# Three edits to the order of work at the norms of a two-layer hybrid decoder: the second half's row spread, the next panel's low part, and the copy of a row

## The chip, the cores and the metric

The kernel runs on one core of one Trainium2 chip, as one launch. The metric is the device time of that launch in microseconds (us). The engines named below are TensorE (PE; its weight loads are PEld), VectorE (DVE), ScalarE (ACT), GpSimd (POOL) and the queue of SyncE (SP), which issues the DMAs. Each engine runs its own instructions in order, and they wait for each other through semaphores.

## The reference, cut to what matters

One inference step of a two-layer decoder over 512 prompt tokens and 8 single-token samples, 520 columns in all, with a model width of 1024:

```python
for l in range(DEPTH):                                   # DEPTH = 2
    if l == N_A: kv_rows = shared_kv(x, kv_norm, w_kv, b_f)
    h = rmsnorm(x, norm_mix_pre[l]);  z = h @ w_in[l]
    ...                                                  # S5 in layer 0, attention in layer 1, memory attention in both
    o = concat([seq_out, mem_out]) @ w_out[l]
    x = x + rmsnorm(o, norm_mix_post[l])
    f = conv_ffn(rmsnorm(x, norm_ffn_pre[l]), w_up[l], conv_w[l], conv_b[l], w_down[l], conv_prev[l])
    x = x + rmsnorm(f, norm_ffn_post[l])
# rmsnorm(x, g) = x * rsqrt(mean(x*x, -1) + EPS) * g
```

The change concerns the places where `x = x + rmsnorm(...)` is followed at once by the norm and the first product of the next part: from w_out to w_up in layer 0, from w_down of layer 0 to w_in of layer 1, and from w_out to w_up in layer 1. The fourth such sum, at the very end, has no product behind it.

## The kernel before, in words

Activations lie transposed: 128 rows of features by 520 columns of tokens, 8 such tiles of features (KD = 8), and the columns are treated in two halves of 264 and 256 (`HALF`). A weight matrix is taken in panels of 128 output features, two slots in turn (`raw`, `w_hi`, `w_lo`, panel q in slot q % 2). Each product is made of three matmuls, high weight by high activation, high by low and low by high, so a weight panel and every activation tile is split into a high part (made by ACT) and a low part (made by DVE or POOL, source minus high part).

At one of the three norms, the engines work off four hand-written orders that run beside each other. Tiles are counted 0 to 15 here: 0 to 7 are the features of the first half of the columns, 8 to 15 those of the second.

DVE, in `post_norm` (from L1877): it reads the last two panels of the product before, makes the reciprocal of the first half's root (`reciprocal_cols(0)`), waits for the row that PE spreads over all partitions (`row_spread`), and goes through a loop over i. Step i scales tile i by the row (L1899), adds tile i-1 to the residual (L1908), and makes the low part of tile i-2 (`split_lo`, L1323). Into that loop other work is set at fixed steps: at i = 6 the low part of the second weight panel (`lo(PH[ph][2] + 9)`, L1255), at i = 7, ahead of the scaling, the reciprocal of the second half (`reciprocal_cols(1)`, L1281), at i = 8, ahead of the scaling, the wait for the second half's row, and at i = 13 the reciprocal of the first half of the next norm.

ACT, in `post` (L2729): for each tile the high part (`split_hi`, L2382) and the square (L2736). At fixed tiles it also makes the high part of the second weight panel (`HI_NEXT` = 4, L2310), the root of the second half (`ROOT_1` = 5, L2364), the high part of the third panel (`HI_THIRD` = 8, L2322), the root of the next norm's first half (`ROOT_PRE` = 11), and at `ROWS_PRE` = 14, behind tile 14's square and ahead of tile 15's high part, the copy of the next norm's first row into `rstd` (`copy_row`, L2370). Behind the loop come the next norm's second root and second copy.

PE, in `first_pair` (L3034): the first two panels of the next product, interleaved. `block(0, s)` is the first panel's three matmuls for tile s, issued as soon as DVE has made that tile's low part (`x_split`). `block(1, s - LAG)` is the second panel's, five tiles behind (`LAG` = 5), so that the first of them stands at s = 5. `ready(1)` in front of it waits for the second panel's low part. Sums of squares (L2987, L3099) and row spreads (`spread_row`, L3000, eight matmuls each) stand at fixed steps. The spread of the second half's row waits for the reciprocal, and before the change stands behind both blocks of s = 5:

```python
elif s == LAG:
    ready(1)
if s >= LAG:
    block(1, s - LAG)
...
x_split(s)
block(0, s)
...
if s == LAG:
    spread_row(before, 1)
```

SP loads a slot's next weight panel once the low part of the panel in it is made (`lo_made`). POOL makes the low parts of the later panels (L988) and has none in these stretches.

Behind the first pair the product goes on with L2914, where panel q waits until panel q-2 has been read from the accumulators. That first read, by DVE (L1991 and L1992 at the two w_up, L2110 and L2112 at w_in), needs the next norm's two rows in `rstd`.

Of the kernel before, what the change touches and what calls it, by code (L numbers as in the profile page):

```python
# [24 lines left out]
ALU = mybir.AluOpType  # L25
# [7 lines left out]
HALF = ((0, 264), (264, NT))  # L33
D = 1024
KD = D // P
# [27 lines left out]
class Own:  # L63
# [11 lines left out]
    def tell(self, ins, sem, value):  # L75

        ins.then_inc(sem, 1)
        self.last = (sem, value)
# [131 lines left out]
LAST_READ = 4  # L210
ACT_CHUNKS = 4
KV_HI = 4
RECIP_1, ROOT_1, HI_NEXT, ROOT_PRE, RECIP_PRE, ROWS_PRE, HI_THIRD = 7, 5, 4, 11, 13, 14, 8
LO_NEXT, LAST_READ_END = 6, 5
LAG, SPUN = 5, (0, 0, 0, 2, 2)
K_FIRST = (2, 3)
READ_SIXTH = 2
# [102 lines left out]
def program(nc, I, O):  # L320
# [4 lines left out]
    with ctx:  # L325
# [242 lines left out]
        def s_(name):  # L568
            if name not in S:
                S[name] = sem(name)  # L570
            return S[name]
# [48 lines left out]
        def stat_row(job):  # L620

            o = big[2 * (PH["down11"][2] % 2)] if job == ("ms", "d1", 1) else bank(job)
            return o[:, ROW:ROW + HALF[job[2]][1] - HALF[job[2]][0]]

        def gain(name, k, l=0):
            c = OFF[name] + (l * KD if name not in ("kv", "dskip", "bglu") else 0) + k
            return gains[:, c:c + 1]
# [601 lines left out]
        def _(dve):  # L1229
# [46 lines left out]
            def reciprocal_cols(n):  # L1276

                root, recip = stat_cols_at(ncol[0], n)
                ncol[0] += 1
                dve.wait_ge(s_("root_cols"), ncol[0])  # L1280
                tell(V.reciprocal(recip, root), s_("rstd_ready"), 3 + ncol[0])  # L1281
# [595 lines left out]
            def post_norm(ph, add, name, l, stat_name, nxt, nl):  # L1877

                stats, done = f"{stat_name[0]}{l}", npost[0] * 2 * KD
                read_half(ph, 6, 0, add)  # L1880
                read_half(ph, 7, 0, add)
                sync()
                if nxt is not None:
                    lo_first(PH[ph][2] + 8)
                last_read = LAST_READ if nxt is not None else LAST_READ_END
                reciprocal_cols(0)
                first = ncol[0]
                row_spread(first)
                steps = [k for _, k in by_half()]
                npost[0] += 1  # L1890
                for i in range(2 * KD + 2):
                    if i == (RECIP_1 if nxt is not None else KD):
                        reciprocal_cols(1)
                    if i == KD:
                        row_spread(first + 1)
                    if i < 2 * KD:
                        n, k = steps[i]
                        c = slice(*HALF[n])
                        tell(V.scalar_tensor_tensor(y[:, k, c], y[:, k, c], gain(name, k, l),  # L1899
                                                    stat_row(("ms", stats, n)), ALU.mult, ALU.mult),  # L1900
                             s_("y_scaled"), done + i + 1)
                    if 1 <= i <= 2 * KD:
                        n, k = steps[i - 1]
                        c = slice(*HALF[n])
                        dve.wait_ge(s_("y_scaled"), done + i)
                        if k == KD - 1 and (nxt is not None or n == 0):
                            dve.sem_inc(place(("ms", stats, n))[2], 1)
                        tell(V.tensor_tensor(x[:, k, c], x[:, k, c], y[:, k, c], ALU.add), s_("x_updated"), done + i)  # L1908
                    if nxt is not None and i >= 2:
                        n, k = steps[i - 2]  # L1910
                        c = slice(*HALF[n])
                        split_lo(k, x[:, k, c], gain(nxt, k, nl), c)
                    if i == READ_SIXTH:
                        read_half(ph, 6, 1, add)
                    if nxt is not None and i == LO_NEXT:
                        lo(PH[ph][2] + 9)
                    if i == last_read:
                        read_half(ph, 7, 1, add)
                        sync()
                    if nxt is not None and i == RECIP_PRE:  # L1920
                        reciprocal_cols(0)
                if nxt is not None:
                    reciprocal_cols(1)
                    lo(PH[ph][2] + 10)
# [369 lines left out]
        def _(act):  # L2294
# [72 lines left out]
            def copy_row(name, n, i):  # L2367

                act.wait_ge(s_("row_spread"), i)
                freed(own, A.activation(rstd[:, slice(*HALF[n])], stat_row(("ms", name, n)), ACT.Copy), ("ms", name, n))  # L2370
# [358 lines left out]
            def post(ph, stats, name, nxt, nl):  # L2729

                kb, n, base, after = PH[ph]
                for i, (half, k) in by_half():
                    c = slice(*HALF[half])
                    act.wait_ge(s_("x_updated"), 2 * KD * ny[0] + i + 1)
                    split_hi(k, x[:, k, c], gain(nxt, k, nl), c)
                    A.activation(y[:, k, c], x[:, k, c], ACT.Square).then_inc(s_("xsq_made"), 1)  # L2736
                    if i == READ_SIXTH:
                        square_half(ph, 6, 1)
                    if i == LAST_READ:
                        square_half(ph, 7, 1)  # L2740
                    if i == ROOT_1:
                        root_cols(stats, 1)
                    if i == HI_NEXT:
                        hi(PH[after][0], base + n + 1)
                    if i == ROOT_PRE:
                        root_cols(name, 0)
                    if i == ROWS_PRE:
                        copy_row(name, 0, ncol[0])
                    if i == HI_THIRD:
                        hi_third(base + n + 2)  # L2750
                root_cols(name, 1)
                copy_row(name, 1, ncol[0])
                ny[0] += 1
# [119 lines left out]
        def _(pe):  # L2873
# [160 lines left out]
            def first_pair(base, name, before):  # L3034

                add = x_stats(name)

                def ready(p_):
                    pe.wait_ge(panel_read, base + p_ - 1)
                    pe.wait_ge(lo_made, base + p_ + 1)  # L3040

                def block(p_, s):
                    slot, (b_, k) = (base + p_) % 2, divmod(s, KD)
                    c0, c1 = HALF[b_]
                    wh, wl = (w_hi[slot], w_lo[slot]) if p_ else (first_hi, first_lo)
                    for n_, (w, r) in enumerate(((wh, x_hi), (wh, x_lo), (wl, x_hi))):
                        ins = pe.matmul(big[2 * slot + b_][:, 0:c1 - c0], w[:, k, :], r[:, k, c0:c1],  # L3047
                                        start=(k == 0 and n_ == 0), stop=(k == KD - 1 and n_ == 2))
                    if s == 2 * KD - 1:
                        ins.then_inc(panel_done, 1)  # L3050

                def spin(count):
                    o = big[2 * (base % 2) + 1]
                    for i in range(count):
                        pe.matmul(o[:, P * (i % 2):P * (i % 2) + P], meanw[:], ident[:], start=True, stop=True)

                pe.wait_ge(panel_read, base - 1)
                for s in range(2 * KD):
                    if s < LAG:
                        spin(SPUN[s])  # L3060
                    if s == 0:
                        pe.wait_ge(lo_made, base + 1)
                    elif s == LAG:
                        ready(1)
                    if s >= LAG:
                        block(1, s - LAG)
                    if s == 2 * KD - 1:
                        for a_ in SUMMED[s]:
                            add(*divmod(a_, KD))
                    x_split(s)  # L3070
                    block(0, s)
                    if s == STATS_1:
                        post_stats(before, 1)
                    if s in SUMMED and s < 2 * KD - 1:
                        for a_ in SUMMED[s]:
                            add(*divmod(a_, KD))
                    if s == LAG:
                        spread_row(before, 1)
                    elif s == KD + LAG:
                        spread_row(name, 0)  # L3080

                for s in range(2 * KD - LAG, 2 * KD):
                    block(1, s)
                    if s == 2 * KD - LAG:
                        spread_row(name, 1)
                nsplit[0] += 2 * KD
# [695 lines left out]
```

## Time and profile before

| | us |
|---|---|
| median of 3 runs | 1483.59 |
| lowest and highest of them | 1482.33 and 1484.62 |
| the profiled execution's own time | 1481.53 |
| its span, first to last instruction | 1479.8 |
| PE busy in it | 1402.7 (95%) |
| mean granted clock of PE | 0.982 of full speed |

The profile is one execution. Times of rows are counted from the start of its span; the launch's own time is 1.73 us longer than the span.

### The profile page before, as it was taken

Reading aid. Unit: us, or ns where it says so; the run is one execution under the profiler, and the core shown is the slowest. Engines: PE = TensorE matmul, PEld = TensorE weight load, DVE = VectorE, ACT = ScalarE, POOL = GpSimd, SP = SyncE. Lnnn points to the kernel's source line nnn. Section 1 sums busy time; section 2 is a strip of 40 time slices with the busy share of each in tenths; the row PEclk is TensorE's granted clock in tenths of the full one; section 3 lists DMA queues with packets and bytes.
Section 4 is the critical chain, followed back from the end, with each engine's and each line's share of the span. In section 5 each row is a group of like instructions: output and inputs, shape, how many; then the busy total and the mean of one; then the engine's idle time right before and its main releaser. Section 6 shows DMA issues by size and latency. Waiting matters only on the chain.

```text
span 1479.8 us, 33802 instructions
## 1 busy us (share of the span) xinstructions
PE 1402.7 (95%) x12779; PEld 1309.2 (88%) x12779; DVE 942.7 (64%) x1606; ACT 593.6 (40%) x1067; POOL 632.8 (43%) x421
## 2 busy tenths in 40 slices
PE   6996988989999999999899989999999999999998
PEld 6995778979999999999889966557989999999997
DVE  5787787576773176755658688653677661377755
ACT  4563674354432144432434235431454431243323
POOL 1597332303434334343269878302213443444341
PEclk9996999999999999999999999999999999999999
DMA  6361345213334232342236769994223233232331
GB/s 175 102 150 44 68 111 164 86 47 98 90 103 106 69 98 85 92 117 88 67 110 194 207 190 306 334 336 148 82 58 99 85 91 108 72 99 85 101 110 58
DMA packets 283957, 178.80 MB, mean 121 GB/s; under 512 B 48505, under 2 KB 269709, under 8 KB 283841
## 3 DMA queue, kind: packets, MB, share of 16 engines
q1 hardware_dynamic: 283280, 177.30, 40.9%
q8 instruction: 67, 1.10, 0.3%
q14 instruction: 34, 0.27, 0.1%
q10 hardware_dynamic: 576, 0.13, 0.1%
HBM read 167.10 MB, written 10.63 MB: 120 GB/s over the span
## 4 chain that ended last, share of the span: by engine, by line
PE 73%; DVE 8%; issue 8%; ACT 4%; SPq 3%; POOL 2%; DMA 1%; DVEq 0%; ACTq 0%; POOLq 0%
PE big L2914 58%; PE big L3015 3%; SPq L637 2%; PE misc L3130 2%; PE big L2930 1%; ACT toep L2587 1%; DVE y L1899 1%; DVE x L1908 1%; DVE x_lo L1323 1%; POOL w_lo L988 1%; PE misc L3421 1%; SPq L834 1%; PE misc L3000 1%; PE big L3047 1%; PE big L2935 1%
## 5 line engine op out<-in xcount | busy, mean ns | idle before, releaser
L988 POOL TENSOR_TENSOR w_lo<-raw,w_hi 128x1024 fp32r<-128x1024 f32 (+2 forms) x151 | 389.2, 2579 | 690.2 <-ACT w_hi L2310 430.4
L2310 ACT ACTIVATE w_hi<-raw 128x1024 fp32r<-128x1024 f32 (+2 forms) x172 | 191.3, 1113 | 548.3 <-PE big L2914 496.4
L2914 PE MATMUL big<-x_hi,w_hi 128*128 128x264 f32 (+1 forms) x1948 | 398.3, 286 | 4.8 <-DVE x_lo L1321 1.6
L2914 PE MATMUL big<-x_hi,w_lo 128*128 128x264 f32 (+1 forms) x1948 | 392.9, 283 | 0.0
L2914 PE MATMUL big<-x_lo,w_hi 128*128 128x264 f32 (+1 forms) x1948 | 391.0, 282 | 0.0
L2914 PEld LDWEIGHTS big<-x_hi,w_hi 128*128 128x128 f32 x1948 | 299.7, 188 | 9.1 <-issue 3.2
L2914 PEld LDWEIGHTS big<-x_lo,w_hi 128*128 128x128 f32 x1948 | 299.4, 188 | 0.0
L2914 PEld LDWEIGHTS big<-x_hi,w_lo 128*128 128x128 f32 x1948 | 299.2, 188 | 0.0
L1996 DVE SCALAR_TENSOR_TENSOR yc<-uc,convw,yc 128x512 f32<-128x512 f32 x88 | 129.2, 1468 | 112.5 <-ACT yc L2768 112.5
L2914 PE MATMUL big<-h_hi,w_lo 128*128 128x264 f32 (+1 forms) x528 | 106.5, 283 | 0.0
L2914 PE MATMUL big<-h_lo,w_hi 128*128 128x264 f32 (+1 forms) x528 | 106.2, 282 | 0.0
L2914 PE MATMUL big<-h_hi,w_hi 128*128 128x264 f32 (+1 forms) x528 | 106.1, 282 | 0.0
L2914 PEld LDWEIGHTS big<-h_lo,w_hi 128*128 128x128 f32 x528 | 81.0, 188 | 0.0
L2914 PEld LDWEIGHTS big<-h_hi,w_lo 128*128 128x128 f32 x528 | 80.9, 188 | 0.0
L2914 PEld LDWEIGHTS big<-h_hi,w_hi 128*128 128x128 f32 x528 | 80.8, 188 | 0.0
L1127 POOL TENSOR_TENSOR areas<-areas,qb 128x768 f32<-128x768 f32 x41 | 74.6, 1832 | 8.7 <-DMA areas<-in_cache_k 7.9
L2024 DVE COPY y<-big 128x264 f32 (+1 forms) x32 | 12.2, 424 | 103.0 <-PE big L2914 88.6
L2001 DVE SCALAR_TENSOR_TENSOR yc<-uc,convw,yc 128x512 f32<-128x512 f32 x88 | 66.2, 752 | 12.7 <-DVE yc L1999 0.3
L2768 ACT ACTIVATE yc<-uc,convw 128x520 f32<-128x520 f32 x88 | 72.2, 821 | 0.8
L1248 DVE TENSOR_TENSOR sumsq<-sumsq,sq 128x520 f32<-128x520 f32 x20 | 57.7, 2883 | 20.5 <-ACT sq L2716 20.5
L2382 ACT ACTIVATE x_hi<-x,gains 128x264 fp32r<-128x264 f32 (+2 forms) x64 | 35.3, 561 | 36.9 <-DVE x L1908 28.9
L2764 ACT ACTIVATE newconv<-uc 128x10 f32 (+1 forms) x88 | 19.4, 220 | 69.2 <-DVE uc L1992 69.0
(499 smaller groups left out, 2435.8 us busy)
## 6 DMA issues: line engine op xcount, KB each, us to landing
raw<-in_w_up SPq DMA_DIRECT2D x88, 512.0 KB, 3.9
raw<-in_w_down SPq DMA_DIRECT2D x32, 704.0 KB, 4.6
areas<-in_cache_k SPq DMA_DIRECT2D x41, 384.0 KB, 4.6
areas<-in_cache_v SPq DMA_DIRECT2D x41, 384.0 KB, 4.6
raw<-in_w_in SPq DMA_DIRECT2D x16, 512.0 KB, 3.7
raw<-in_w_out SPq DMA_DIRECT2D x16, 512.0 KB, 3.7
raw<-in_w_kv SPq DMA_DIRECT2D x12, 512.0 KB, 4.1
spare<-in_cache_k SPq DMA_DIRECT2D x12, 384.0 KB, 4.5
```

Of the source, the lines that this page charges most:

```text
L637: sp.dma_start(dst, src, **kw).then_inc(s_(sm), 16)
L988: pool.tensor_tensor(w_lo[slot][:, 0:kb, :], raw[slot][:, 0:kb, :], w_hi[slot][:, 0:kb, :].bitcast(F32), ALU.subtract).then_inc(lo_made, 1)
L1127: own.tell(pool.tensor_tensor(p, p, qb[b % 2][:].rearrange("p (a d) -> p a d", a=2), ALU.mult), s_("k_product"), n + 1)
L1248: ins = V.tensor_tensor(sumsq[:], sumsq[:], sq[:, m % 2, :], ALU.add)
L1996: st(V.scalar_tensor_tensor(yy[:, 0:T], uu[:, 1:1 + T], w_[1], yy[:, 0:T], ALU.mult, ALU.add))
L2001: st(V.scalar_tensor_tensor(yy[:, 0:T], uu[:, 0:T], w_[0], yy[:, 0:T], ALU.mult, ALU.add))
L2310: A.activation(w_hi[slot][:, 0:kb, :], raw[slot][:, 0:kb, :], ACT.Copy).then_inc(hi_made, 1)
L2382: ins = A.activation(o, src, ACT.Copy, scale=1.0 if g is None else g)
L2768: A.activation(yy[:], uu[:, 2:2 + NT], ACT.Identity, bias=convw[:, 1 - l, bass.ds(it + (f * KH + half * KF + 132), 1)], scale=convw[:, 1 - ...
L2914: ins = pe.matmul(big[2 * slot + b_][:, 0:c1 - c0], w[:, k, :], r[:, c0:c1], start=(k == 0 and n_ == 0), stop=(k == kb - 1 and n_ == 2))
L3015: return pe.matmul(big[2 * slot + b_][:, 0:c1 - c0], w[slot][:, k, :], r[:, c0:c1], start=(k == 0 and n_ == 0), stop=(k == kb - 1 and n_ = ...
L3130: return pe.transpose(o, src, ident[0:n, 0:n])
```

## The change

In `post_norm`, where a product follows, the second weight panel's low part moves from step 6 to step 7, and there it and the second half's reciprocal stand behind the step's scaling, addition and low part, the reciprocal first. At step 8 the wait for the second row and the first scaling with it move behind the addition and the low part of that step. In `first_pair` the second half's row spread moves ahead of the second panel's first block. In `post` the copy of the next norm's first row moves behind the whole loop. The last norm (`nxt` is None) keeps its order. No instruction is added or removed.

```diff
-                for i in range(2 * KD + 2):
-                    if i == (RECIP_1 if nxt is not None else KD):
-                        reciprocal_cols(1)
+                def scaled(i):
+                    n, k = steps[i]
+                    c = slice(*HALF[n])
                     if i == KD:
                         row_spread(first + 1)
-                    if i < 2 * KD:
-                        n, k = steps[i]
-                        c = slice(*HALF[n])
-                        tell(V.scalar_tensor_tensor(y[:, k, c], y[:, k, c], gain(name, k, l),
-                                                    stat_row(("ms", stats, n)), ALU.mult, ALU.mult),
-                             s_("y_scaled"), done + i + 1)
+                    tell(V.scalar_tensor_tensor(y[:, k, c], y[:, k, c], gain(name, k, l),
+                                                stat_row(("ms", stats, n)), ALU.mult, ALU.mult),
+                         s_("y_scaled"), done + i + 1)
+
+                for i in range(2 * KD + 2):
+                    if nxt is None and i == KD:
+                        reciprocal_cols(1)
+                    if i < 2 * KD and (i != KD or nxt is None):
+                        scaled(i)
...
+                    if nxt is not None and i == KD:
+                        scaled(i)
+                    if nxt is not None and i == RECIP_1:
+                        reciprocal_cols(1)
+                        lo(PH[ph][2] + 9)
                     if i == READ_SIXTH:
                         read_half(ph, 6, 1, add)
-                    if nxt is not None and i == LO_NEXT:
-                        lo(PH[ph][2] + 9)
...
-                    if i == ROWS_PRE:
-                        copy_row(name, 0, ncol[0])
                     if i == HI_THIRD:
                         hi_third(base + n + 2)
+                copy_row(name, 0, ncol[0])
                 root_cols(name, 1)
...
                     elif s == LAG:
+                        spread_row(before, 1)
                         ready(1)
...
-                    if s == LAG:
-                        spread_row(before, 1)
-                    elif s == KD + LAG:
+                    if s == KD + LAG:
                         spread_row(name, 0)
```

## Rows read from the trace of the kernel before

**Rows 1.** The page: the chain by engine; a DMA issue: count, size, us to landing

```profile
PE 73%; DVE 8%; issue 8%; ACT 4%; SPq 3%; POOL 2%; DMA 1%; DVEq 0%; ACTq 0%; POOLq 0%
...
raw<-in_w_up SPq DMA_DIRECT2D x88, 512.0 KB, 3.9
```

**Rows 2.** Timeline of DVE, first norm: start, duration, line, [idle before <-releaser]

```profile
310.80 0.49 DVE L1323 SCALAR_TENSOR_TENSOR x_lo<-x,gains,x_hi 128x264 fp32r<-128x264 f32 x1
311.89 1.23 DVE L1255 TENSOR_TENSOR w_lo<-raw,w_hi 128x1024 fp32r<-128x1024 f32 x1 [0.60 <-ACT w_hi L2310]
313.03 0.55 DVE L1281 RECIPROCAL sd<-sd 128x64 f32<-128x64 f32 x1
313.49 0.39 DVE L1899 SCALAR_TENSOR_TENSOR y<-y,gains,misc 128x264 f32<-128x264 f32 x1
...
316.19 0.48 DVE L1899 SCALAR_TENSOR_TENSOR y<-y,gains,misc 128x256 f32<-128x256 f32 x1 [1.56 <-PE misc L3000]
316.59 0.43 DVE L1908 TENSOR_TENSOR x<-x,y 128x264 f32<-128x264 f32 x1
316.93 0.49 DVE L1323 SCALAR_TENSOR_TENSOR x_lo<-x,gains,x_hi 128x264 fp32r<-128x264 f32 x1
317.33 0.47 DVE L1899 SCALAR_TENSOR_TENSOR y<-y,gains,misc 128x256 f32<-128x256 f32 x1
...
320.38 0.49 DVE L1323 SCALAR_TENSOR_TENSOR x_lo<-x,gains,x_hi 128x256 fp32r<-128x256 f32 x1
...
328.48 0.49 DVE L1323 SCALAR_TENSOR_TENSOR x_lo<-x,gains,x_hi 128x256 fp32r<-128x256 f32 x1 [2.01 <-ACT x_hi L2382]
```

**Rows 3.** Timeline of ACT, first norm

```profile
310.81 1.04 ACT L2310 ACTIVATE w_hi<-raw 128x1024 fp32r<-128x1024 f32 x1
311.76 0.50 ACT L2382 ACTIVATE x_hi<-x,gains 128x264 fp32r<-128x264 f32 x1
...
312.48 0.30 ACT L2364 ACTIVATE sd<-misc,eps 128x64 f32<-128x64 f32 x1
...
327.66 0.39 ACT L2370 ACTIVATE rstd<-misc 128x264 f32<-128x264 f32 x1 [1.47 <-PE misc L3000]
```

**Rows 4.** Timeline of PE, first norm

```profile
312.66 0.28 PE L3047 MATMUL big<-x_hi,first_lo 128*128 128x264 f32 x1
313.26 0.37 PE L3047 MATMUL big<-x_hi,w_hi 128*128 128x264 f32 x1 [0.32 <-DVE w_lo L1255]
...
314.68 0.39 PE L3047 MATMUL big<-x_hi,first_hi 128*128 128x264 f32 x1 [0.82 <-DVE x_lo L1323]
...
315.15 1.00 PE L3000 MATMUL misc<-sd,ident 128*128 128x64 f32 x8
315.96 0.37 PE L3047 MATMUL big<-x_hi,w_hi 128*128 128x264 f32 x1
...
324.67 0.38 PE L3047 MATMUL big<-x_hi,first_hi 128*128 128x256 f32 x1 [0.53 <-DVE x_lo L1323]
...
328.67 0.65 PE L3099 MATMUL misc<-y,meanw 128*32 128x64 f32 x32
...
333.02 0.51 PE L2914 MATMUL big<-x_hi,w_hi 128*128 128x264 f32 x2
```

**Rows 5.** Timeline of DVE, second norm: the wait for the second row

```profile
712.73 0.48 DVE L1899 SCALAR_TENSOR_TENSOR y<-y,gains,misc 128x256 f32<-128x256 f32 x1 [1.56 <-PE misc L3000]
```

**Rows 6.** Stretches of the second and first norm: us, busy by engine, granted clock, DMA

```profile
714.40:718.30 3.90, 3.90 (x56) 3.55 (x54) 3.90 (x11) 3.33 (x9) 0.00 (x0) 0.56 0.00 0
...
317.40:321.00 3.60, 3.27 (x56) 2.62 (x56) 3.60 (x11) 3.30 (x9) 0.00 (x0) 1.00 0.05 6
```

**Rows 7.** The chain that ended last, in order of time, behind the norms

```profile
345.14 111.98 PE big L2914 x930
...
730.75 2.40 POOL w_lo L988
...
928.08 4.62 DMA areas<-in_cache_k
```

More of the change, by code:

```diff
@@ L212 @@
 KV_HI = 4
-RECIP_1, ROOT_1, HI_NEXT, ROOT_PRE, RECIP_PRE, ROWS_PRE, HI_THIRD = 7, 5, 4, 11, 13, 14, 8
-LO_NEXT, LAST_READ_END = 6, 5
+RECIP_1, ROOT_1, HI_NEXT, ROOT_PRE, RECIP_PRE, HI_THIRD = 7, 5, 4, 11, 13, 8
+LAST_READ_END = 5
 LAG, SPUN = 5, (0, 0, 0, 2, 2)
```

## The prediction

> **What bounds the kernel now.** I read the page first: the chain that ended last lies on PE for 73% of the span and on DVE for 8% [rows 1]. Nearly all of the kernel is one long row of matmuls, as the 930 that follow each other in 111.98 us [rows 7], which is 0.12 us a matmul and 0.36 us for a block of three. The change touches none of that. It touches the three norms that have a product behind them, and there the views by time matter. In the timeline of PE at the first norm the reader sees waits ahead of first-panel blocks, all for a low part that DVE has still to make: 0.82 us ahead of tile 5, 0.53 us ahead of tile 12 [rows 4]. So DVE leads there, and PE follows. In the timeline of DVE the same stretch shows two idle gaps in an otherwise closed row: 0.60 us ahead of the second panel's low part, which waits for ACT's high part, and 1.56 us ahead of the first scaling of the second half, which waits for PE's row spread [rows 2]. The second norm shows the same 1.56 us [rows 5], and the third again: three places in all. So the question is what these 2.16 us become, and whether PE can use what DVE gains.
>
> **Why DVE waits 1.56 us now.** The reciprocal of the second half ends at 313.03 + 0.55 = 313.58 [rows 2]. PE could spread it at once, but the spread stands behind the first-panel block of tile 5, whose low part is made only after the reciprocal. PE gets that block at 314.68, the spread runs from 315.15 to 316.15, and the scaling starts at 316.19 [rows 2, 4].
>
> **The order of DVE after the change, step by step, first norm.** Times continue the profiled execution. A step's three instructions start 0.40, 0.34 and 0.40 us behind each other (scaling to addition, addition to low part, low part to scaling; from 316.19, 316.59, 316.93, 317.33) [rows 2].
> - Tile 4's low part starts at 310.80 as before, so scaling 7 starts at 311.20 and addition 6 at 311.60, ending at 312.03.
> - Tile 5's low part could start at 311.94, but needs its high part, which ACT makes behind the second panel's high part, from 311.76 to 312.26 [rows 3]. It starts at 312.29: a new wait of 0.35.
> - The reciprocal could start at 312.69; its root runs on ACT from 312.48 to 312.78 [rows 3]. It starts at 312.82 (a wait of 0.13) and ends at 313.37.
> - The second panel's low part follows 0.46 behind (the pace from 313.03 to 313.49), at 313.28, and ends at 314.51. ACT's high part for it ended at 311.85 [rows 3], so the gap of 0.60 is gone.
> - Addition 7 follows 1.14 behind (the pace from 311.89 to 313.03), at 314.42, tile 6's low part at 314.76, and scaling 8 may start at 315.16.
> - PE starts the spread at 313.42 and is done 1.00 later [rows 4], at 314.42. That is 0.74 before DVE asks: the spread now costs nothing, covered by the panel's low part. Without that cover it would cost its 1.00.
> - The steps that follow are ordinary ones: scaling 9 starts 0.40 behind scaling 8, at 315.56, with addition 8 and low part 7 now behind it, against 317.33 before [rows 2].
>
> So scaling 9 comes **1.77 us** earlier: the two gaps, from start to start 0.69 (311.20 to 311.89) and 1.65 (0.40 behind tile 5's low part to 316.19), less the new waits of 0.35 and 0.13, and less some 0.09 by which scaling 7 ran closer behind the reciprocal than it now does behind a low part. Two steps on, ACT's copy of the third panel stands ahead of tile 9's high part, before and after; by ACT's own pace I get tile 9's low part at 318.63 against 320.38, **1.75 us** earlier, and take that. Up to tile 14 the sequence on DVE and ACT is then the same as before, so tile 12's low part comes 1.75 earlier too.
>
> **Can PE use it?** A block behind a wait takes 0.47 (314.68 to 315.15), a spread 0.81 (315.15 to 315.96), 40 small sums about 0.81 as an estimate (32 take 0.65) [rows 4]. PE leaves tile 4 at 312.78, waits for the reciprocal until 313.42, and ends the spread's share at 314.23. What is now queued behind the spread on PE is the second panel's first block, and behind that tile 5's. That block waits for the second panel's low part: 314.51, and 0.14 more (313.12 to 313.26 before) [rows 2, 4], so 314.65. This is 1.39 later than before, and it is the price of the edit. Then 315.12; four blocks to 316.56; a wait for tile 7 until 316.84; a wait for tile 8 from 317.67 to 317.96; the sums until 319.24; five blocks to 321.14; waits of 0.26 for tile 11 and 0.69 for tile 12, which it takes at 322.92 instead of 324.67. So the waits behind the spread hold 1.5 us of spare time, and the later block is inside them. Behind tile 12 PE works through the same list as before, up to the third panel: 333.02 - 324.67 = 8.35 us [rows 4]. That panel starts at about 331.27, **1.75 us earlier**.
>
> **The moved copy.** Tile 15's high part no longer waits for the copy at 327.66 [rows 3], so its low part comes at about 324.9 instead of 328.48 [rows 2]. But PE reaches the sums that need tile 15's square only through its own list; before, it took them without a gap worth naming. I cost the move at nothing on PE's side: at most 0.1 us. The copy itself (0.39) hides in ACT's wait for those sums. Without parts one and two it would be worth about as little.
>
> **What hangs on the moved instructions.** The second panel's low part frees its slot, so SP's load of the fourth panel is issued 1.4 us later. It lands 3.9 us after issue [rows 1], near 319, and is asked for after 331. POOL has nothing in the stretch. The last norm keeps its order: nothing there.
>
> **Does it carry to the end?** Behind the first norm PE runs alone for 111.98 us. Behind the second, POOL's chain of low parts and two fills leads, starting from a low part at 730.75, which starts from the pair's last block; it moves with it. In the attention part the chain passes through page loads, the last at 928.08 [rows 7], and these are issued as buffers come free. I take all three gains as carried: 3 x 1.75 = **5.25 us**. The profiled execution took 1481.53, so it would take 1476.3; the median, 2.06 above it, goes from 1483.59 to **1478.3**.
>
> **The clock.** After the waits of the second norm the granted clock was 0.56 for 3.90 us (mostly the 1.2 GHz level), while the first norm, with the same waits, kept 1.00 [rows 6]. Such a dip takes 3.90 x 0.44 = 1.7 us of work; before the change the waits absorbed it. After, 1.5 are spare, so a dip costs 0.2 where they take it in, and 1.7 where they don't. The sum takes no dip beyond what the waits hold. The Trainium skill (TensorE: Matmul & The Clock Gate, "HAM oscillation — how this bites in real kernels") speaks against putting waits between short bursts of matmuls, since they bring the half clock back. The trace agrees at one norm of three. By that rule, a dip at all three would leave 3 x 1.55 = 4.65 us, a time of 1478.9.
>
> **Bounds.** Per norm, at most 1.85 (with the 0.1 of the copy), at least 0.05 (a dip that no wait takes in): 1478.0 to 1483.4. I stand near the upper gain because the waits are counted, and one row shows a dip absorbed whole.
>
> **Rivals.**
> - *The wait moves to PE.* The second panel's low part now comes 1.39 us later, and PE, in order, holds tiles 5 and 6 behind it. If each restart costs more than counted, the spare is used up and about half the gain stays: 3 x 0.87 = 2.6, a time of 1481.0. For it: PE waits there in any case. Against: four waits to spare. 0.09.
> - *Dips at all norms*, absorbed in part: between 1478.9 and 1480.5. 0.12.
> - *Later transfers take it back.* If the page loads of the attention keep their own pace, the first two gains are lost and 1.75 stay: 1481.8. For it: the chain passes through DMA there. Against: the first page can't be loaded before the second norm's panels are split. 0.08.
> - *Slower: the half clock stays.* The new wait for the reciprocal stands right before the blocks. Each microsecond at half clock loses 0.5; the gain and the spare, 3.25 us, are used up after 6.5 us a norm. If it lasted from 314 to 331, a norm would lose 8.5, end 5.25 later, and the kernel would take 1499. Against: the one dip ended within 3.90 us. 0.03.
> - *The edits do nothing:* true of the copy alone, as said; of all three, no.
>
> **How the numbers follow.** The forecast holds 0.68: 1478.3, give or take the 1 us by which the runs before differ. A change of 0.2%, 2.97 us, is what a measurement can tell from none. Forecast and the dips make "faster" 0.80 of 1; the wait on PE and the transfers make "same" 0.17; the half clock "slower" 0.03. The range starts at 1476.2 (all bounds of the gain, and runs 1.8 below) and goes to 1481.1, which takes in the dips and the wait on PE.
>
> **What would show it.** In the timeline of DVE after: no gap ahead of the second half's first scaling, about 0.35 ahead of tile 5's low part, the reciprocal ahead of the panel's low part. On PE: the spread right behind the reciprocal, then a wait of some 0.4 for the panel's low part, and 18.6 us instead of 20.4 from tile 4's last matmul (312.66) to the third panel (333.02) [rows 4]. The prediction is wrong if that stretch shrinks by less than 1 us, or if it shrinks and the stages behind the norms grow.

## The result, and the profile after

The changed kernel took 1473.96 us (median of 5 runs, 1472.3 to 1480.69) against 1483.59 for the kernel before (5 runs, 1482.29 to 1484.62); the ratio is 0.995, with a 95% interval of 0.9928 to 0.9972. So it is faster, as forecast, but the median lies 2.2 us under the low end of the stated range. The profiled execution, one of the five, took 1480.69 us with a span of 1478.9: only 0.9 us less than the span before. Both figures are far from 5.25, in opposite directions. So the traces have to be compared stretch by stretch, and not by their ends.

The chain in order of time gives the marks. A norm's stretch runs here from the start of the pair's matmuls ahead of it to the first low part that POOL makes behind it. Of the kernel before (the end of the second norm's stretch is 730.75 [rows 7]; start, duration, what):

```profile
293.84 7.02 PE big L3015 x58
...
342.62 2.40 POOL w_lo L988
...
687.51 9.46 PE big L3015 x78
...
1053.51 7.02 PE big L3015 x58
...
1102.23 2.39 POOL w_lo L988
```

The same view of the changed kernel:

```profile
294.53 7.02 PE big L3020 x58
...
341.43 2.39 POOL w_lo L988
343.94 111.98 PE big L2919 x930
...
686.32 9.45 PE big L3020 x78
...
727.73 2.40 POOL w_lo L988
...
1054.29 7.02 PE big L3020 x58
...
1101.15 2.40 POOL w_lo L988
```

The three stretches went from 48.78, 43.24 and 48.72 us to 46.90, 41.41 and 46.86: shorter by 1.88, 1.83 and 1.86, together 5.57. The 930 matmuls behind the first norm take 111.98 us in both [rows 7]: there the gain is carried whole. What the profiled execution lost again lies where no edit was made. It came to the first norm 0.69 us later, and from the last 48 matmuls of the K and V product to the third norm it took 200.01 us instead of 197.43.

Inside the first norm, the timeline of DVE after the change (start, duration, line, [idle before <-releaser]), to be read beside [rows 2]:

```profile
311.49 0.48 DVE L1323 SCALAR_TENSOR_TENSOR x_lo<-x,gains,x_hi 128x264 fp32r<-128x264 f32 x1
...
312.97 0.49 DVE L1323 SCALAR_TENSOR_TENSOR x_lo<-x,gains,x_hi 128x264 fp32r<-128x264 f32 x1 [0.26 <-ACT x_hi L2388]
313.49 0.55 DVE L1281 RECIPROCAL sd<-sd 128x64 f32<-128x64 f32 x1
313.95 1.16 DVE L1255 TENSOR_TENSOR w_lo<-raw,w_hi 128x1024 fp32r<-128x1024 f32 x1
315.03 0.42 DVE L1911 TENSOR_TENSOR x<-x,y 128x264 f32<-128x264 f32 x1
315.37 0.49 DVE L1323 SCALAR_TENSOR_TENSOR x_lo<-x,gains,x_hi 128x264 fp32r<-128x264 f32 x1
315.78 0.86 DVE L1896 SCALAR_TENSOR_TENSOR y<-y,gains,misc 128x256 f32<-128x256 f32 x2
...
319.21 0.49 DVE L1323 SCALAR_TENSOR_TENSOR x_lo<-x,gains,x_hi 128x256 fp32r<-128x256 f32 x1
...
325.47 0.48 DVE L1323 SCALAR_TENSOR_TENSOR x_lo<-x,gains,x_hi 128x256 fp32r<-128x256 f32 x1 [0.18 <-ACT x_hi L2388]
```

Tile 4's low part starts at 311.49, against 310.80 before. The two gaps of 0.60 and 1.56 us are gone; the first two scalings of the second half, shown as one row at 315.78, follow without an idle time. New are the 0.26 ahead of tile 5's low part and some 0.12 ahead of the reciprocal, which starts 0.52 behind that low part where the pace is 0.40. From tile 4's low part to tile 9's it is 7.72 us, against 9.58 before: 1.86 less.

The timeline of PE in the same stretch, beside [rows 4]:

```profile
313.34 0.28 PE L3052 MATMUL big<-x_hi,first_lo 128*128 128x264 f32 x1
314.09 1.10 PE L3005 MATMUL misc<-sd,ident 128*128 128x64 f32 x8 [0.47 <-DVE sd L1281]
315.26 0.36 PE L3052 MATMUL big<-x_hi,w_hi 128*128 128x264 f32 x1
...
317.43 0.39 PE L3052 MATMUL big<-x_hi,first_hi 128*128 128x264 f32 x1
...
323.49 0.39 PE L3052 MATMUL big<-x_hi,first_hi 128*128 128x256 f32 x1 [0.53 <-DVE x_lo L1323]
...
327.49 0.65 PE L3103 MATMUL misc<-y,meanw 128*32 128x64 f32 x32
...
331.83 0.51 PE L2919 MATMUL big<-x_hi,w_hi 128*128 128x264 f32 x2
```

The spread stands right behind the reciprocal, then comes the second panel's first block. PE still waits 0.53 us for tile 12's low part, so DVE still leads up to there. From tile 4's last matmul to the third panel it is 18.49 us, against 20.36.

### The profile page after: what moved, and what is told of

Same layout as the page of the kernel before. It is cut to its first block, busy times and chain, and to the rows that moved or that the text cites. A ratio compares the mean times of both kernels' runs of the same rounds, so it can differ in the third digit from the quotient of the medians.

```text
span 1478.9 us, 33802 instructions
## 1 busy us (share of the span) xinstructions
PE 1402.9 (95%) x12779; PEld 1310.2 (89%) x12779; DVE 941.0 (64%) x1606; ACT 592.7 (40%) x1067; POOL 630.8 (43%) x421
## 4 chain that ended last, share of the span: by engine, by line
PE 75%; DVE 8%; issue 8%; ACT 5%; POOL 2%; DMA 2%; SPq 1%; DVEq 0%; ACTq 0%; POOLq 0%
PE big L2919 59%; PE big L3020 3%; PE misc L3134 1%; PE big L2935 1%; ACT toep L2593 1%; DVE y L1896 1%; DVE x_lo L1323 1%; POOL w_lo L988 1%; DVE x L1911 1%; PE misc L3425 1%; PE big L2940 1%; PE big L3357 1%; PE misc L3005 1%; PE misc L3274 1%; PE misc L3581 1%
```

## The experiments

Two questions were open. Which of the edits makes the 1.83 to 1.88 us a norm? And is the gain of the whole 5.6 us (theory A: the rest is scatter of untouched stretches) or 9.6 (theory B: the earlier arrival makes later stages faster too)? The kernels that take only a part of the change have three sets of names, and each edit is made at the norms in its set:

```diff
+EARLY_SPREAD, LATE_LOW, LATE_COPY = ('f0', 'x1', 'f1'), ('f0', 'x1', 'f1'), ('f0', 'x1', 'f1')
...
+                moved = stat_name[1] in LATE_LOW
...
-                    if nxt is not None and i == RECIP_1:
+                    if moved and i == RECIP_1:
                         reciprocal_cols(1)
                         lo(PH[ph][2] + 9)
...
+                if name in LATE_COPY:
+                    copy_row(name, 0, ncol[0])
...
+                        if name in EARLY_SPREAD:
+                            spread_row(before, 1)
                         ready(1)
```

**All, and one norm at a time.** The first has the full sets, the others one name in each: `'f0'`, `'x1'`, `'f1'`.

> The changed kernel once more, at all three norms. Theory A (the three norms give 1.87 us each, and what the runs show beyond that is other stages that differ from execution to execution): 5.6 us under the kernel before on average, single runs from 2 to 10 us under it. Theory B (the earlier arrival of the later stages makes them faster too, by some 4 us): 9 to 10 us under it in nearly every run, as in four of the five runs first measured.

> All three edits at the first norm alone. Both theories expect 1.9 us in the norm's own stretch. Theory A: 1.9 us under the kernel before in all. Theory B: more than that, up to 6 us, if the stages that gain lie between the first norm and the attention.

> All three edits at the second norm alone. Theory A: 1.8 us under the kernel before. Theory B: 4 to 6 us if it is the attention part that gains from an earlier start.

> All three edits at the third norm alone, behind which nothing but closed rows of matmuls follows. Both theories: 1.9 us under the kernel before, no more. A larger gain would speak against both.

All four ran on one chip, where the kernel before took 1480.02 us (29 runs, 1476.39 to 1485.49). All three norms: 1474.69, ratio 0.9961 (0.9945 to 0.9976), or 5.8 us. One norm alone: ratios 0.9993 (0.9981 to 1.0005), 0.9997 (0.9986 to 1.0008) and 0.9988 (0.9976 to 1.0001). None of the three shows more than theory A's 1.9 us (0.0013) as its middle value. The extra 4 us of theory B, if they came with the first or second norm, should have shown there; they don't. The times alone don't resolve a single norm, but the stretches do, each to a few hundredths (the table below).

**The parts, at all norms.** In turn, only `EARLY_SPREAD` is filled, only `LATE_LOW`, only `LATE_COPY`, and all but `LATE_COPY`.

> The earlier row spread on PE alone, at all three norms; DVE's and ACT's orders as before. My steps: the reciprocal still stands behind the second panel's low part, which waits 0.60 us for its high part; the spread then starts right behind the reciprocal and DVE waits about 0.1 us for it in place of 1.56. So each norm's stretch gets 1.5 us shorter. Rival (the two edits only work together, since the spread needs the earlier reciprocal): under 0.5 us a norm.

> DVE's new order alone, at all three norms; the spread stands behind both blocks of its step as before. My steps: the wait of 0.60 us goes, but the block that waits for the panel's low part, 1.4 us later, now holds up the spread, and DVE waits about 1.4 us for it behind tile 6's low part: 0.4 us shorter a norm. Rival (the panel's low part behind the reciprocal is what gains): 1 us or more a norm.

> The moved copy alone, at all three norms. My steps: tile 15's low part comes some 1.8 us earlier, and PE doesn't use it: 0 to 0.1 us shorter a norm. Rival (the last tile is on the path that sets the end): over 0.5 us a norm.

> All but the moved copy, at all three norms: the copy stands ahead of tile 15's high part as before. My steps: PE waits at most 0.1 us for tile 15's square, so each stretch is 1.8 to 1.9 us shorter than before. Rival (with the rest quicker, the last tile does set the end): 0.3 us or more of the gain is missing.

Each of the four was run once (1476.06, 1477.18, 1480.63 and 1474.96 us, beside one run of 1479.67 of the kernel before), so only the stretches are compared. The spread alone made them 1.41, 1.38 and 1.37 us shorter: my steps, and the rival is out. In its timelines PE starts the spread behind a wait of 0.68 us for the reciprocal, and the gap on DVE ahead of the second half shrinks to about a quarter of a microsecond (0.24 more than the pace, 313.05 to 313.69):

```profile
312.54 1.10 PE L3014 MATMUL misc<-sd,ident 128*128 128x64 f32 x8 [0.68 <-DVE sd L1283]
```

```profile
313.05 0.49 DVE L1325 SCALAR_TENSOR_TENSOR x_lo<-x,gains,x_hi 128x264 fp32r<-128x264 f32 x1
313.69 0.48 DVE L1900 SCALAR_TENSOR_TENSOR y<-y,gains,misc 128x256 f32<-128x256 f32 x1
```

DVE's new order alone gained 0.50 us at the second and third norm, as expected, and lost 0.45 at the first. There the clock interfered. In its stretches (us, busy by engine, granted clock, DMA) the granted clock stands at 0.50, the 1.2 GHz level, after PE had waited 1.64 us in one piece for the panel's low part; the spread took 1.80 us instead of 1.00, and DVE waited for it. At the other two norms PE waited as long (1.64 and 1.62 us), and the clock stayed. PE at the first norm, its stretches, and DVE:

```profile
313.63 0.36 PE L3061 MATMUL big<-x_hi,w_hi 128*128 128x264 f32 x1 [1.64 <-DVE w_lo L1257]
...
314.61 1.80 PE L3014 MATMUL misc<-sd,ident 128*128 128x64 f32 x8
```

```profile
312.00:314.60 2.60, 0.97 (x6) 1.00 (x7) 2.22 (x4) 1.28 (x4) 0.00 (x0) 0.92 0.00 0
314.60:317.00 2.40, 2.40 (x13) 2.40 (x13) 0.55 (x2) 0.08 (x1) 0.00 (x0) 0.50 0.78 219
```

```profile
316.45 0.87 DVE L1900 SCALAR_TENSOR_TENSOR y<-y,gains,misc 128x256 f32<-128x256 f32 x2 [2.23 <-PE misc L3014]
```

The copy alone changed the stretches by +0.01, +0.02 and +0.02 us, and without it the others keep all they gained (46.91, 41.40, 46.89). It is worth nothing here, though its low part does come earlier: with the copy left in its place, DVE waits 2.01 us ahead of tile 15's low part, and 0.18 with it moved. So the gain is 1.39 for the spread and 0.50 for the order, where the clock leaves it alone; together 1.89, against 1.86 on average for all.

**One copy later, one low part later.** Two variants of the changed kernel. In the first, ACT makes the second panel's high part one tile later. In the second, DVE makes its low part behind the first scaling of the second half.

```diff
-RECIP_1, ROOT_1, HI_NEXT, ROOT_PRE, RECIP_PRE, HI_THIRD = 7, 5, 4, 11, 13, 8
+RECIP_1, ROOT_1, HI_NEXT, ROOT_PRE, RECIP_PRE, HI_THIRD = 7, 5, 5, 11, 13, 8
```

> The changed kernel with ACT's high part of the second panel one tile later (HI_NEXT 5 in place of 4, behind the second half's root). By the steps that held so far: tile 5's high part and the root no longer stand behind the 1.05 us copy, so DVE's new waits of 0.26 and some 0.1 us go, and the panel's low part waits about 0.1 us for its later high part: each norm's stretch some 0.35 us shorter than with the change (46.55, 41.07, 46.5 us), 1 us in all, 6.6 us under the kernel before. Rival (the high part becomes the late one): the stretches stay or get longer by up to 0.5 us.

```diff
                         scaled(i)
+                        lo(PH[ph][2] + 9)
                     if nxt is not None and i == RECIP_1:
                         reciprocal_cols(1)
-                        lo(PH[ph][2] + 9)
```

> The changed kernel with the second panel's low part one step later still, behind the first scaling of the second half. Nothing is left to hide the row spread, and the second panel's blocks start about 1.5 us later. By my count PE has 1.5 us of waits to spare behind the spread, so only DVE's wait for the spread shows: 0.3 to 0.6 us longer a norm than with the change. Rival (the later panel moves the wait to PE, which has nothing to spare): 1.5 us or more longer, back to about the time before.

The later high part made each stretch 0.23, 0.25 and 0.21 us shorter than with the change (46.67, 41.16, 46.65): the direction was right, the size two thirds. The whole took 1474.92 us, ratio 0.9966 (0.9954 to 0.9978) to 1480.5 on its chip; 0.7 us more can't be seen in that.

The later low part, run once (1483.61 us), is the test of the spare time on PE that the prediction counted. The first norm took 47.51 us, 0.61 longer than with the change, and DVE's wait for the spread is 0.52 of it. PE's block came 1.7 us later behind tile 5's low part (4.03 us behind it, against 2.29) and cost almost nothing by itself, so the spare was there; the 0.61 is about the expected 0.3 to 0.6. But the other two norms took 43.97 and 49.19, longer by 2.56 and 2.33: the rival's size, though by the clock. At all three PE waited 1.80 us in one piece, and at two the clock fell behind it. DVE's wait and PE's at the first norm, PE at the third, and the stretches of the first and third:

```profile
314.47 0.48 DVE L1896 SCALAR_TENSOR_TENSOR y<-y,gains,misc 128x256 f32<-128x256 f32 x1 [0.52 <-PE misc L3005]
```

```profile
316.23 0.36 PE L3052 MATMUL big<-x_hi,w_hi 128*128 128x264 f32 x1 [1.80 <-DVE w_lo L1255]
...
1077.18 0.56 PE L3052 MATMUL big<-x_hi,w_hi 128*128 128x264 f32 x1 [1.80 <-DVE w_lo L1255]
```

```profile
316.00:319.00 3.00, 2.77 (x23) 2.80 (x24) 3.00 (x9) 2.16 (x5) 0.00 (x0) 1.00 0.48 140
1075.00:1078.00 3.00, 1.20 (x8) 1.09 (x8) 2.58 (x5) 0.57 (x3) 0.00 (x0) 0.68 0.00 0
1078.00:1081.00 3.00, 3.00 (x15) 3.00 (x15) 3.00 (x9) 2.97 (x7) 0.00 (x0) 0.50 0.59 175
```

**Both kernels once more, unchanged.**

> The kernel before, unchanged, measured as if it were a change. Theory A (stretches that no edit touches differ from execution to execution, and the first comparison met the kernel before high): a ratio of 1.000 with an interval of about 0.0015 to each side, and single runs over 5 us or more. Theory B (the kernel before really takes 1483 to 1484, and 9.6 us is the gain): runs within 2 or 3 us around 1483.6.

> The changed kernel, unchanged, once more. Theory A: 5 to 6 us under the runs of the kernel before on the same chip. Theory B: 9 to 10 us under them. Both: norm stretches of 46.9, 41.4 and 46.9 us.

The kernel before, measured as if it were a change: 1480.66 us (12 runs, 1477.04 to 1484.11) against 1481.05 (23 runs, 1475.78 to 1484.97), ratio 0.9994 (0.9981 to 1.0007). So single runs of the same code lie up to 9 us apart, and 1483.59 lies high among them. The changed kernel on that chip: 1476.57 (12 runs, 1473.28 to 1480.47), ratio 0.9967 (0.9952 to 0.9981), or 4.9 us. Theory A holds; theory B's 9 to 10 us lie outside this interval (2.8 to 7.1 us) and that of the first group (3.6 to 8.1), so it is out.

**The table that settles it.** Worked out from the chain of each run as above, in us: the norms' stretches; the time to the first norm; the 48 matmuls of the one panel (`kvf`) ahead of the K and V product; and the time from the last 48 matmuls of the K and V product to the third norm.

| run | norm 1 | norm 2 | norm 3 | to norm 1 | 48 matmuls | to norm 3 |
|---|---|---|---|---|---|---|
| before, first trace | 48.78 | 43.24 | 48.72 | 293.84 | 6.22 | 197.43 |
| before, again | 48.77 | 43.27 | 48.74 | 292.27 | 7.53 | 199.80 |
| copy alone | 48.79 | 43.26 | 48.74 | 292.78 | 6.20 | 197.88 |
| first norm alone | 46.91 | 43.27 | 48.75 | 293.78 | 7.51 | 195.71 |
| second norm alone | 48.77 | 41.42 | 48.73 | 292.32 | 6.19 | 200.32 |
| third norm alone | 48.76 | 43.25 | 46.89 | 292.59 | 6.19 | 197.55 |
| after, first trace | 46.90 | 41.41 | 46.86 | 294.53 | 7.53 | 200.01 |
| after, from the first group | 46.90 | 41.43 | 46.88 | 291.29 | 6.19 | 197.56 |
| after, again | 46.91 | 41.43 | 46.87 | 293.90 | 6.19 | 197.68 |

The left three columns answer to the edits and to nothing else, to 0.03 us. The right three answer to no edit and differ by 3.2, 1.3 and 4.6 us. They hold most of the scatter of the whole time; from the third norm's end to the end of the span the same traces differ by some 1.2 us more. The first pair of traces is then explained: 5.57 gained in the norms; 0.69, 1.31 and 2.58 lost again in untouched stretches; 0.99 left, and the spans differ by 0.9. For the 48 matmuls the reason is in the traces: 6.19 to 6.22 us with a granted clock of 1.00 in the 25 us around them, 7.51 to 7.53 with 0.93. In all of the traces PE starts them behind the same single wait of 1.89 us; behind it the clock fell in 6 of the 14 kept traces and held in 8. Here is the longer form of the changed kernel and the shorter of its repetition, and then the first of the 48 in a trace of either kind (the kernel before, again, and the changed one, again):

```profile
769.79 7.53 PE big L3611 x48
```

```profile
766.57 6.19 PE big L3623 x48
```

```profile
771.24 0.77 PE L3607 MATMUL big<-x_hi,w_hi 128*128 128x264 f32 x2 [1.89 <-DVE x_lo L1323]
```

```profile
769.20 0.48 PE L3611 MATMUL big<-x_hi,w_hi 128*128 128x264 f32 x2 [1.89 <-DVE x_lo L1323]
```

For the time to the third norm the clock goes along in part: the three longest (199.80 to 200.32) have a granted clock of 0.96 in it, the shortest (195.02, DVE's order alone) 0.99. For the time to the first norm I found no such order, and its scatter stays open.

## Why the prediction was right or wrong

- **The gain of a norm** was put at 1.75 us and measured 1.83 to 1.88. The steps stand as written: the spread is covered, and the reciprocal and the panel's low part come in the forecast order. Tile 5's low part starts 1.48 us behind tile 4's, forecast 1.49; the view's 0.26 counts from the end of the addition, the forecast 0.35 from the pace. About 0.1 us was mis-sized, most of it because the panel's low part took 1.16 and not 1.23 us in its new place and what followed came 1.08 behind it and not 1.14.
- **PE can use it:** right. Waits for tiles 7, 8, 11 and 12 remain after the change (0.27, 0.29, 0.25 and 0.68 us beyond the pace, 1.5 together as counted), and at the norm where the clock stayed the later low part, 1.7 us late, cost PE almost nothing.
- **The copy at nothing:** right, 0.02 us or less either way.
- **What hangs on the moved instructions; it carries to the end:** right. The 111.98 us of matmuls behind the first norm and the second norm's chain moved whole; the fourth panel's load, 1.3 us later beside the norm's start (forecast 1.4), was not missed. The rival of the later transfers, 1.75 us in all, lies below the intervals of both groups, and the time to the third norm is no longer for an earlier arrival: 197.56 and 197.68 in the changed kernel's later traces, 197.43 and 199.80 in the two of the kernel before. In the first pair the stages behind the norms did grow, which the prediction had named as a sign of being wrong; the repetitions show that as scatter.
- **The clock:** the rivals did not come in. That waits had absorbed the old dip is borne out: the second norm took 43.24 us with it and 43.27 in the repeated trace without it. In none of the nine norm stretches of the three traces of the changed kernel does the granted clock fall. That it could have is shown by the variants in which PE waits 1.62 to 1.80 us in one piece: half clock at three of six norms, and a cost of 0.95 to 1.95 us each. The Trainium skill (TensorE: Matmul & The Clock Gate, "HAM oscillation — how this bites in real kernels") warns of waits between short bursts of matmuls, in an example of long waits on transfers. The traces of these variants agree at three norms of six; the change's own wait of 0.47 had no such effect.
- **The step that failed is "give or take the 1 us by which the runs before differ"**, and with it the range that starts at 1476.2. I took the spread of three runs, 2.29 us, for the scatter of the kernel, although the profiled execution, 1481.53, already lay below all three. Over 23 runs on one chip it is 9.2 us, in the traces nearly all from untouched stretches, and the median of the kernel before in three later groups was 1480.02 to 1481.05, not 1483.59. The centre of 1478.3 hung on that one median; from 1480.02 to 1481.05 the same gain leads to 1474.8 to 1475.8. In the two groups with the most runs, the gain by the median was 5.3 and 4.5 us, around the forecast 5.25; in the first comparison the same code showed 9.6. The interval of that first ratio, 4.2 to 10.7 us, held 5.25 as well. Why the first five runs of the kernel before all lay at 1482.29 or more is not settled: only 15 of the 75 later ones did, so five of five is hardly chance alone, and no run tells what else it was.

## What to carry to other kernels

When an engine works a list in order, put an instruction that another engine waits for ahead of work that can be waited for later: a row spread of 1 us moved ahead of two blocks gave 1.4 us at each of three places. Then fill the answer's delay with the work that was displaced, and count how late that work may come; waits in pieces of half a microsecond were free here, a single one of 1.8 us cost about 2 us at two norms of three. For an effect of 0.4%, compare the stretches of two traces between marks, which agree to 0.03 us, before a median of a few runs, whose single times scatter by 9, and don't take the spread of three runs for the range.

## What the runs showed of the hardware

A single wait of PE of 1.62 to 1.80 us, with short bursts of matmuls around it, was followed by the 1.2 GHz level at three norms of six, and the 1.89 us ahead of the 48 matmuls in 6 traces of 14. The shorter waits of the old order, as the 0.82 us [rows 4], were followed by it at one of the three norms of the first trace [rows 6] and at none of the twelve in the later traces that keep that order (the copy's place apart). Matmuls then started 0.22 us behind each other and not 0.12. So the same code met the half clock in one execution and not in the next, and which of them meets it the runs don't show.
